# Attention with a second, small attention beside it: three small products moved into the next head's key unit

## The chip, the cores and the metric

The kernel runs on one core of one Trainium2 chip. The metric is the time of one execution on the device in microseconds (us); lower is better. Before the change three timed runs gave 3564.54, 3567.18 and 3567.50 us, so the median is 3567.18 us. One further execution was profiled; its own time stands in the table below.

The engines are named as the profile names them: PE is the matrix engine (TensorE), PEld its loading of weights, DVE the vector engine, ACT the scalar engine, POOL the general engine (GpSimd), SP the engine that issues transfers.

## The reference

One step of a two-layer decoder with 1024 prompt tokens and 8 sample sequences of 8 new tokens each (64 sample tokens), model width 1024. Layer 0 is a gated delta rule with an MLP, layer 1 a differential attention with an MLP. The change lies in the attention of layer 1. Per head it computes, cut to what matters:

```
s = concat([einsum("bqhmd,bkhmd->bhmqk", q, k) for k in keys]) * 64 ** -0.5   # m: two maps
p = softmax(where(mask, s, min))
a = p[:, :, 0] - lam * p[:, :, 1]                                             # maps combined
o = sum(einsum("bhqk,bkhe->bqhe", a_i, v_i) for a_i, v_i in zip(parts, values))
o = rmsnorm(o, subln) * (1 - lam_init)
```

There are 8 heads. For the prompt, keys and values are those of the prompt itself. For the samples they are 256 cached positions per sequence, fetched by a page table, and the 8 new ones.

## The kernel before

**Number formats.** Large projections are made in three products: each weight slab is split into a high and a low part (w_hi, w_lo), the input likewise (x_hi, x_lo), and hi*hi, lo*hi and hi*lo are added up in one PSUM bank (line 1896 in the attention).

**Order of work.** Each engine runs a program that is written out by hand; semaphores tie the engines together. Nothing reorders instructions on an engine: where PE waits, all that is behind it waits too. The attention loops over 8 heads (`over_heads`): heads 0, 1, 6 and 7 are written out, heads 2 to 5 are a loop of two rounds over two heads. Head h of the attention also makes keys, queries and values of head h+1 ("units"): three slabs (k, q, v), each in three column groups of 364, 364 and 360 tokens, so nine units per head, each of 8 x 3 = 24 products. Their products are put between the steps of attention of head h. Head 7 has no such units.

**One head on PE**, in order: cached keys are transposed, the head's keys and values are turned to token order, the sample tile's scores are made in PSUM bank 4 (lines 2064 to 2068), then the scores of prompt tile 0 (`scores`, lines 1929 to 1936). Then PE waits for `b_sv` (the sample softmax) and `b_vc` (values copied out of PSUM by ACT) and makes three products at line 2076: the probabilities of the 64 samples for both maps (`sample_probs`, 128 rows) times the tile `combine`, which holds for each sample and map the reciprocal of the softmax sum (for the second map with a factor that carries lambda); so the two maps are combined and transposed at once, into PSUM bank 5. Then follow the scores of tile 1, the first key unit of the next head (bank 7), the transpose of tile 0's combined probabilities (`probs_transpose`, line 1948), the second key unit (bank 5), and so on up to tile 7. The sample tile's values are multiplied much later (`values`, line 1968, 32 products of 8 columns and one more), behind the scores of tile 5.

**What leads to the three products.** DVE takes the maximum of the sample scores (line 2493) and negates it, ACT makes the exponentials and their sum (line 2276), DVE takes the reciprocal, multiplies it and makes `combine` (lines 2498 to 2502).

**What follows from them.** ACT copies bank 5 to `sample_probs_t` (lines 2305 and 2306) and releases `b_sc`. In ACT's program these copies stand behind the exponentials of tile 0 and ahead of those of tile 1 (line 2288). The transpose of tile 0 waits for `b_sc`, since the second key unit writes bank 5 again.

Of the kernel before, what the change touches and what calls it, by code (L numbers as in the profile page):

```python
# [23 lines left out]
P = 128  # L24
D = 1024
KC = D // P
SEQ = 1024
NB, NQ = 8, 8
NS = NB * NQ
# [88 lines left out]
def program(nc, x_prompt, x_sample, cache_k, cache_v, page_table, state_delta, state_conv,  # L118
# [43 lines left out]
    PS = nc.alloc_psum_tensor("ps", [P, 8, 512], F32)  # L162
# [101 lines left out]
    def tile_width(t):  # L264
        return P if t < SEQ // P else NS
# [1442 lines left out]
    SPB = mem.tensor("sample_probs", [P, PAST + NS])  # L1708
    CM = mem.tensor("combine", [P, NS])
# [22 lines left out]
    b_un = Steps(nc, "kqv_unit_products", 6)  # L1732
# [19 lines left out]
    b_sv = Steps(nc, "sample_softmax", 5)  # L1752
    b_se = Steps(nc, "sample_exp")
    b_sa = Steps(nc, "sample_combined")
# [21 lines left out]
    def att_slab(j, a, s):  # L1776

        return Slab(N_ATT + 6 * j + 3 * a + s) if isinstance(j, int) else Slab(N_ATT + 3 * a + s, 6, j)
# [113 lines left out]
    def unit_products(s, bank, g, ks):  # L1892

        for k in ks:
            for t, (w, x) in enumerate(((WH, XH), (WH, XL), (WL, XH))):
                mm = nc.tensor.matmul(PS[:, bank, 0:WIDTH[g]], w[s.slot][:, k, :], x[:, k, g * GRP:g * GRP + WIDTH[g]],  # L1896
                                      start=(k == 0 and t == 0), stop=(k == KC - 1 and t == 2))
        return mm
# [16 lines left out]
    def scores(pe, h, a, i):  # L1915

        K, Q = KS[a]
        d = slice((i % 4) * P, (i % 4 + 1) * P)
        queries = [Q[map_rows(m), i * P:(i + 1) * P] for m in range(2)]
        for m in range(2):  # L1920
            if 2 <= i < 4:
                pe.wait_ge(b_ex.sem, b_ex.at(h, 2 * (i - 2) + m + 1))
            elif i >= 4:
                pe.wait_ge(b_ex.sem, b_ex.at(h, 2 * (i - 1) + m + 1))
        for c in range(i // 4 + 1):
            n = min(i * P - 512 * c, 512)
            if n > 0:
                for m in range(2):
                    nc.tensor.matmul(PS[:, score_bank(i, m) + c, 0:n], queries[m],  # L1929
                                     K[map_rows(m), 512 * c:512 * c + n], start=True, stop=True)  # L1930
        for m in range(2):
            nc.tensor.matmul(PS[:, score_bank(i, m) + i // 4, d], queries[m], K[map_rows(m), i * P:(i + 1) * P],
                             start=True, stop=False)
        for part in range(2):
            for m in range(2):
                mm = nc.tensor.matmul(PS[:, score_bank(i, m) + i // 4, d], IDH[map_rows(m), part, :],
                                      MDH[map_rows(m), part, :], start=False, stop=part == 1)
                if part == 1:
                    mm.then_inc(b_s.sem, 1)

    def probs_transpose(pe, h, i):
        pe.wait_ge(b_av.sem, b_av.at(h, 4 * i + 4))
        if i > 0:
            pe.wait_ge(b_tc.sem, b_tc.at(h, i))
        else:
            pe.wait_ge(b_sc.sem, b_sc.at(h))
        for t in range(i + 1):
            mm = nc.tensor.transpose(PS[:, 4 + t // 4, (t % 4) * P:(t % 4 + 1) * P], PB[i % 2][:, 0, t * P:(t + 1) * P],
                                     IDENT[:, :])
        mm.then_inc(b_tt.sem, 1)  # L1950

    def values(pe, h, p):

        i = out_tile(p)
        if p > 0:
            pe.wait_ge(b_oc.sem, b_oc.at(h, 2 * p))
            pe.wait_ge(b_on.sem, b_on.at(h, 2 * p - 1))
        else:
            pe.wait_ge(b_on.sem, b_on.at(h, 0))
        if i < NT:  # L1960
            pe.wait_ge(b_tc.sem, b_tc.at(h, i + 1))
            for t in range(i + 1):
                mm = nc.tensor.matmul(PS[:, 6, 0:P], VT[:, t, :], PT[i % 2][:, t, :], start=(t == 0), stop=(t == i))  # L1963
        else:
            pe.wait_ge(b_vin, 16 * NB * NPG * (h + 1))
            for n in range(NB * NPG):
                b = n // NPG
                nc.tensor.matmul(PS[:, 6, b * NQ:(b + 1) * NQ], CP[:, n, :], PTS[:, n % NPG, b * NQ:(b + 1) * NQ],
                                 start=(n == 0), stop=False, skip_group_check=True)
            mm = nc.tensor.matmul(PS[:, 6, 0:NS], VT[0:NS, NT, :], PTS[0:NS, 2, :], start=False, stop=True,  # L1970
                                  skip_group_check=True)
        mm.then_inc(b_pv.sem, 1)

    def out_sum(pe, h, p):
        pe.wait_ge(b_oc.sem, b_oc.at(h, 2 * p + 2))
        i = out_tile(p)
        w = tile_width(i)
        mm = nc.tensor.matmul(PS[:, 6, SUMS:SUMS + w], ONES[:, :], SQO[p % 2][:, 0:w], start=True, stop=i == NT)  # L1978
        if i < NT:
            mm = nc.tensor.matmul(PS[:, 6, SUMS:SUMS + w], SC[:, i, 3, 0:1].to_broadcast([P, P]), IDENT[:, :],  # L1980
                                  start=False, stop=True)
        mm.then_inc(b_os.sem, 1)
# [29 lines left out]
    def att_tensor(pe):  # L2012
# [3 lines left out]
        def body(j, a):  # L2016
            h = 2 * j + a
# [21 lines left out]
            for g in range(3):  # L2039
                for x in range(3):  # L2040
                    u = 3 * g + x
                    w = tile_width(u)
                    mm = nc.tensor.transpose(PS[0:w, g, x * P:(x + 1) * P], K[:, u * P:u * P + w], IDENT[:, :])
# [6 lines left out]
            for g, bank in enumerate((3, 7, 5)):  # L2050
                if bank == 5:
                    pe.wait_ge(b_pc.sem, b_pc.at(h))
                for x in range(3):
                    u = 3 * g + x
                    w = tile_width(u)
                    mm = nc.tensor.transpose(PS[0:w, bank, x * P:(x + 1) * P], VR[:, u * P:u * P + w], IDENT[:, :])
# [6 lines left out]
            for b in range(NB):  # L2063
                nc.tensor.matmul(PS[:, 4, 0:PAST], QZ[:, b * P:(b + 1) * P],
                                 KCT[:, NPG * b:NPG * (b + 1), :].rearrange("p n c -> p (n c)"),
                                 start=(b == 0), stop=(b == NB - 1))
# [2 lines left out]

            pe.wait_ge(b_kc.sem, b_kc.at(h))  # L2070
            scores(pe, h, a, 0)
            pe.wait_ge(b_sv.sem, b_sv.at(h))
            pe.wait_ge(b_vc.sem, b_vc.at(h))
            for c in range(3):
                w = P if c < 2 else NS
                mm = nc.tensor.matmul(PS[0:w, 5, c * NS:(c + 1) * NS], SPB[:, c * P:c * P + w], CM[:, :],
                                      start=True, stop=True)
            mm.then_inc(b_sa.sem, 1)

            if last:  # L2080
                for i in range(NT):
                    if i + 1 < NT:
                        scores(pe, h, a, i + 1)
                    if i >= 2:
                        out_sum(pe, h, i - 2 if i <= 4 else i - 1)
                    if i == 4:
                        values(pe, h, SAMPLE_AT)
                    probs_transpose(pe, h, i)
                    if i == 4:
                        out_sum(pe, h, SAMPLE_AT)  # L2090
                    if i >= 1:
                        values(pe, h, i - 1 if i <= 3 else i)
                return

            k, q, v = (att_slab(j, a + 1, s) for s in range(3))

            scores(pe, h, a, 1)
            pe.wait_ge(w_lo.sem, w_lo.at(k.n))
            unit_products(k, 7, 0, range(KC)).then_inc(b_un.sem, 1)
            probs_transpose(pe, h, 0)  # L2100
            unit_products(k, 5, 1, range(KC)).then_inc(b_un.sem, 1)

# [65 lines left out]
            values(pe, h, 7)  # L2168

        over_heads(pe, body)  # L2170
        out_sum(pe, H - 1, NT - 1)
        values(pe, H - 1, NT)
# [538 lines left out]
```

## Time and profile before

| | |
|---|---|
| median of three timed runs | 3567.18 us |
| profiled execution, own time | 3563.38 us |
| its span, first to last instruction | 3561.5 us |
| mean granted clock of PE | 0.964 |
| PE busy | 3319.5 us, 93% of the span |
| DVE, ACT, POOL busy | 43%, 32%, 17% |

The table is read so: PE is busy in nearly all of the span and the others are far from it, so time goes where PE stands idle or runs at a lower clock. An idle stretch of PE is listed in the profile with the instruction of another engine that ended it. The granted clock is 1.0 at 2.4 GHz and 0.5 at 1.2 GHz.

### The profile page before, as it was taken

To read this page: it belongs to the slowest core of one execution; us is meant where nothing else is said; L and a number is where in the kernel's file an instruction comes from. 1 tells how busy PE (TensorE), PEld (TensorE's weight loads), DVE (VectorE), ACT (ScalarE), POOL (GpSimd) and SP (SyncE) were. 2 spreads that over 40 slices of the span, in tenths; PEclk is the share of its full clock that TensorE was granted. 3 is DMA by queue.
4 is the path that set the end of the run, shared out by engine and by line. 5 is a ranking of instruction groups with operands and counts; after the bars stand their busy time and mean duration, and the time that the engine had idled before them with its cause. 6 is when DMAs were issued, how large, how long until landed. Compare 5 with 4: busy or idle time off the path is not lost. (4 is left out here: it accounts for less than half of the span.)

```text
span 3561.5 us, 59942 instructions
## 1 busy us (share of the span) xinstructions
PE 3319.5 (93%) x23951; PEld 3173.1 (89%) x23951; DVE 1517.7 (43%) x2295; ACT 1133.5 (32%) x2096; POOL 616.1 (17%) x421
## 2 busy tenths in 40 slices
PE   5899888988879999999998899999989999999998
PEld 4888878887869999999998788888879999999998
DVE  2555555545536222222233455555557322222222
ACT  3443444344431311111113344444452311111111
POOL 0212222123202311111112000000001311111110
PEclk7999999999979999999999899999999999999999
DMA  2010110011001111111111222222211111111111
GB/s 87 24 32 26 32 32 26 26 32 37 20 25 42 48 43 47 42 42 48 48 42 53 55 58 57 60 59 60 61 44 42 42 42 48 48 42 47 43 44 67
DMA packets 255566, 157.90 MB, mean 44 GB/s; under 512 B 10017, under 2 KB 252083, under 8 KB 255283
## 3 DMA queue, kind: packets, MB, share of 16 engines
q1 hardware_dynamic: 255306, 154.08, 15.1%
q8 instruction: 208, 3.41, 0.4%
q14 instruction: 52, 0.42, 0.0%
HBM read 133.39 MB, written 18.42 MB: 43 GB/s over the span
## 5 line engine op out<-in xcount | busy, mean ns | idle before, releaser
L203 PE MATMUL ps<-x_hi,w_hi 128*128 128x364 f32 (+1 forms) x2304 | 545.6, 345 | 19.2 <-DVE w_lo L193 12.0
L203 PE MATMUL ps<-x_lo,w_hi 128*128 128x364 f32 (+1 forms) x2304 | 510.8, 330 | 0.0
L203 PE MATMUL ps<-x_hi,w_lo 128*128 128x364 f32 (+1 forms) x2304 | 508.2, 329 | 0.0
L193 DVE TENSOR_TENSOR w_lo<-w_raw,w_hi 128x1024 fp32r<-128x1024 f32 x200 | 287.3, 1436 | 469.7 <-ACT w_hi L189 469.6
L189 ACT ACTIVATE w_hi<-w_raw 128x1024 fp32r<-128x1024 f32 x200 | 211.7, 1058 | 809.6 <-PE ps L203 594.7
L183 POOL TENSOR_TENSOR w_raw<-w_raw,params 128x1024 f32<-128x1024 f32 x120 | 239.7, 1998 | 1268.7 <-DMA w_raw<-in_w_in_a 447.5
L203 PEld LDWEIGHTS ps<-x_hi,w_hi 128*128 128x128 f32 x2304 | 397.2, 190 | 47.8 <-DVE w_lo L193 13.7
L203 PEld LDWEIGHTS ps<-x_lo,w_hi 128*128 128x128 f32 x2304 | 401.8, 189 | 0.0
L203 PEld LDWEIGHTS ps<-x_hi,w_lo 128*128 128x128 f32 x2304 | 401.2, 189 | 0.0
L1636 DVE TENSOR_TENSOR acc<-ps,acc 128x1092 f32<-128x1092 f32 x128 | 165.6, 1294 | 435.3 <-PE ps L203 435.3
L203 PE MATMUL ps<-hidden_hi,w_hi 128*128 128x364 f32 (+1 forms) x1536 | 339.2, 329 | 0.0
L203 PE MATMUL ps<-hidden_hi,w_lo 128*128 128x364 f32 (+1 forms) x1536 | 338.4, 328 | 0.0
L203 PE MATMUL ps<-hidden_lo,w_hi 128*128 128x364 f32 (+1 forms) x1536 | 338.3, 328 | 0.0
L1656 POOL TENSOR_TENSOR hidden_lo<-tmp,hidden_hi 128x1092 fp32r<-128x1092 f32 x64 | 162.9, 2545 | 798.7 <-ACT hidden_hi L1605 798.7
L203 PEld LDWEIGHTS ps<-hidden_lo,w_hi 128*128 128x128 f32 x1536 | 266.4, 189 | 0.0
L203 PEld LDWEIGHTS ps<-hidden_hi,w_hi 128*128 128x128 f32 x1536 | 266.2, 188 | 0.0
L203 PEld LDWEIGHTS ps<-hidden_hi,w_lo 128*128 128x128 f32 x1536 | 266.0, 188 | 0.0
L1603 ACT ACTIVATE tmp<-tmp 128x1092 f32<-128x1092 f32 x64 | 71.6, 1118 | 417.2 <-DVE tmp L1625 417.2
L1625 DVE SCALAR_TENSOR_TENSOR tmp<-ps,rstd 128x1092 f32<-128x1092 f32 x64 | 82.9, 1296 | 244.3 <-PE ps L203 236.0
L1896 PE MATMUL ps<-x_hi,w_hi 128*128 128x364 f32 (+1 forms) x504 | 177.7, 352 | 4.2 <-DVE mix L2402 4.0
L1896 PE MATMUL ps<-x_lo,w_hi 128*128 128x364 f32 (+1 forms) x504 | 167.2, 332 | 0.0
L1896 PE MATMUL ps<-x_hi,w_lo 128*128 128x364 f32 (+1 forms) x504 | 166.9, 331 | 0.0
(365 smaller groups left out, 5165.2 us busy)
## 6 DMA issues: line engine op xcount, KB each, us to landing
w_raw<-in_w_up SPq DMA_DIRECT2D x64, 512.0 KB, 4.0
w_raw<-in_w_down SPq DMA_DIRECT2D x64, 512.0 KB, 3.4
w_raw<-in_w_in_a SPq DMA_DIRECT2D x32, 512.0 KB, 4.4
w_raw<-in_w_kv SPq DMA_DIRECT2D x16, 512.0 KB, 3.8
cache_pages<-in_cache_k SPq DMA_DIRECT2D x128, 64.0 KB, 1.9
cache_pages<-in_cache_v SPq DMA_DIRECT2D x128, 64.0 KB, 1.9
x_in<-in_x_prompt SPq DMA_DIRECT2D x8, 512.0 KB, 4.4
state_sample<-in_state_delta SPq DMA_DIRECT2D x8, 512.0 KB, 4.2
```

The source lines that it names most:

```text
L183: nc.gpsimd.tensor_tensor(RAW[s.slot][:, :, :], RAW[s.slot][:, :, :], gain(g).unsqueeze(2).to_broadcast([P, KC, P]), ALU.mult).then_inc(w_ ...
L189: nc.scalar.activation(WH[s.slot][:, :, :], RAW[s.slot][:, :, :], ACT.Copy).then_inc(w_hi.sem, 1)
L193: nc.vector.tensor_tensor(WL[s.slot][:, :, :], RAW[s.slot][:, :, :], WH[s.slot][:, :, :].bitcast(F32), ALU.subtract).then_inc(w_lo.sem, 1)
L203: mm = nc.tensor.matmul(PS[:, bank + g, 0:WIDTH[g]], wt, x[:, k, g * GRP:g * GRP + WIDTH[g]], start=(k == 0 and t == 0), stop=(k == chunks ...
L1603: nc.scalar.activation(t, t, ACT.Square).then_inc(self.hid.sem, 1)
L1625: nc.vector.scalar_tensor_tensor(grouped(TMP[up][:, :]), banks(3 * op), 0.0, grouped(RSTD[:, :]), ALU.max, ALU.mult).then_inc(self.free.se ...
L1636: nc.vector.tensor_tensor(grouped(ACC[:, m, :]), banks(3 * ((op + a) % 2)), grouped(ACC[:, m, :]), ALU.add).then_inc(self.free.sem, 1)
L1656: nc.gpsimd.tensor_tensor(HID[par][1][:, s, :], TMP[up][:, :], HID[par][0][:, s, :].bitcast(F32), ALU.subtract).then_inc(self.lo.sem, 1)
L1896: mm = nc.tensor.matmul(PS[:, bank, 0:WIDTH[g]], w[s.slot][:, k, :], x[:, k, g * GRP:g * GRP + WIDTH[g]], start=(k == 0 and t == 0), stop= ...
```

## The change

Two edits in the PE program of the attention. The three products and their wait for `b_sv` become a function, `sample_combine`; the wait for `b_vc` stays ahead of it. In the last head the function is called where the products stood. In heads 0 to 6 it is called after 5 of the 8 steps of the next head's first key unit, that is behind the scores of tile 1 and 15 of the unit's 24 products. No instruction is added or removed apart from the place of the waits; the programs of the other engines are as before.

```
             scores(pe, h, a, 0)
-            pe.wait_ge(b_sv.sem, b_sv.at(h))
             pe.wait_ge(b_vc.sem, b_vc.at(h))
-            for c in range(3):
-                w = P if c < 2 else NS
-                mm = nc.tensor.matmul(PS[0:w, 5, c * NS:(c + 1) * NS], SPB[:, c * P:c * P + w], CM[:, :],
-                                      start=True, stop=True)
-            mm.then_inc(b_sa.sem, 1)
+
+            def sample_combine():
+                pe.wait_ge(b_sv.sem, b_sv.at(h))
+                for c in range(3):
+                    w = P if c < 2 else NS
+                    mm = nc.tensor.matmul(PS[0:w, 5, c * NS:(c + 1) * NS], SPB[:, c * P:c * P + w], CM[:, :],
+                                          start=True, stop=True)
+                mm.then_inc(b_sa.sem, 1)
 
             if last:
+                sample_combine()
                 for i in range(NT):
...
             scores(pe, h, a, 1)
             pe.wait_ge(w_lo.sem, w_lo.at(k.n))
-            unit_products(k, 7, 0, range(KC)).then_inc(b_un.sem, 1)
+            unit_products(k, 7, 0, range(0, 5))
+            sample_combine()
+            unit_products(k, 7, 0, range(5, KC)).then_inc(b_un.sem, 1)
             probs_transpose(pe, h, 0)
```

On PE in head 1, at the place that the products leave: `combine` and `sample_probs` are the operands of the three products, `k_odd` and `q_odd` those of the scores; the semaphores waited for are in brackets.

```order
 L1932 MATMUL ps<-k_odd,q_odd 128x128
 L1936 MATMUL ps<-diag_mask_halves_bf_178,ident_halves_bf_177 128x128 x4
-L2076 MATMUL ps<-combine,sample_probs 128x64 [waits v_token_copied,sample_softmax]
-L2076 MATMUL ps<-combine,sample_probs 128x64
-L2076 MATMUL ps<-combine,sample_probs 64x64
-L1929 MATMUL ps<-k_odd,q_odd 128x128 x2
+L1929 MATMUL ps<-k_odd,q_odd 128x128 [waits v_token_copied]
+L1929 MATMUL ps<-k_odd,q_odd 128x128
 L1932 MATMUL ps<-k_odd,q_odd 128x128 x2
 L1936 MATMUL ps<-diag_mask_halves_bf_178,ident_halves_bf_177 128x128 x4
```

The scores of tile 1 now follow those of tile 0 at once and wait only for the copied values (`v_token_copied` is `b_vc`); the wait for the sample softmax is gone from here.

On PE in head 1, at the place that they come to: the products of `x_hi` and `x_lo` with the weights are the next head's first key unit, in bank 7.

```order
 L1896 MATMUL ps<-x_lo,w_hi_54 128x364
 L1896 MATMUL ps<-x_hi,w_lo_56 128x364
+L2078 MATMUL ps<-combine,sample_probs 128x64 [waits sample_softmax]
+L2078 MATMUL ps<-combine,sample_probs 128x64
+L2078 MATMUL ps<-combine,sample_probs 64x64
 L1896 MATMUL ps<-x_hi,w_hi_54 128x364
 L1896 MATMUL ps<-x_lo,w_hi_54 128x364
```

The three products, with the wait for the sample softmax, now stand between the 15th and the 16th product of the unit, and nine products of the unit follow them before the transpose of tile 0.

## Rows read from the trace of the kernel before

**Rows 1.** The profile's page, busy time of each engine over the span.

```profile
PE 3319.5 (93%) x23951; PEld 3173.1 (89%) x23951; DVE 1517.7 (43%) x2295; ACT 1133.5 (32%) x2096; POOL 616.1 (17%) x421
```

**Rows 2.** Windows, the eight heads: stretch, length, busy per engine, granted clock, DMA, GB/s.

```profile
1980.00:2665.00 685.00, 642.02 (x4305) 574.54 (x4303) 378.15 (x802) 320.05 (x851) 40.52 (x19) 0.93 0.21 57
```

**Rows 3.** Waits of PE in that stretch: who for whom, total us, times, longest.

```profile
PE ps L2076 <- DVE combine L2502: 12.9, 8, 1.7
...
PE ps L1948 <- DVE probs L2489: 0.8, 1, 0.8
```

**Rows 4.** Timeline, head 0: start, duration us, engine, line, instruction, count, [idle before].

```profile
2001.76 0.28 PE L1936 MATMUL ps<-diag_mask_halves_bf,ident_halves_bf 64*128 64x128 bf16 x4
...
2003.30 0.25 DVE L2502 TENSOR_SCALAR combine<-stacked_ident,softmax_scalars 128x64 f32<-128x64 f32 x1
...
2003.61 0.92 PE L2076 MATMUL ps<-combine,sample_probs 128*128 128x64 f32 x6 [1.57 <-DVE combine L2502]
...
2004.46 0.49 PE L1929 MATMUL ps<-k_even,q_even 64*128 64x128 f32 x4
2004.56 0.28 ACT L2305 ACTIVATE sample_probs_t<-ps 128x128 f32<-128x128 f32 x1 [0.99 <-PE ps L2076]
...
2004.74 0.20 ACT L2306 ACTIVATE sample_probs_t<-ps 64x64 f32<-64x64 f32 x1
...
2005.01 0.28 PE L1936 MATMUL ps<-diag_mask_halves_bf,ident_halves_bf 64*128 64x128 bf16 x4
...
2005.21 0.43 PE L1896 MATMUL ps<-x_hi,w_hi 128*128 128x364 f32 x1
...
2006.04 0.47 ACT L2288 ACTIVATE probs<-ps,softmax_scalars 128x256 f32<-128x256 f32 x1 [1.10 <-DVE softmax_scalars L2474]
...
2009.13 0.33 PE L1896 MATMUL ps<-x_hi,w_lo 128*128 128x364 f32 x1
...
2009.30 0.27 PE L1948 MATMUL ps<-ident,probs 128*128 128x128 f32 x1
...
2009.33 0.41 PE L1896 MATMUL ps<-x_hi,w_hi 128*128 128x364 f32 x1
...
2009.58 0.33 PE L1896 MATMUL ps<-x_lo,w_hi 128*128 128x364 f32 x1
...
2010.45 0.48 DVE L2489 SCALAR_TENSOR_TENSOR probs<-probs,softmax_scalars 128x256 f32<-128x256 f32 x1
```

**Rows 5.** Timeline, head 7's three products; and head 0's transpose of tile 1.

```profile
2619.57 0.92 PE L2076 MATMUL ps<-combine,sample_probs 128*128 128x64 f32 x6 [1.57 <-DVE combine L2502]
...
2018.50 0.38 PE L1948 MATMUL ps<-ident,probs 128*128 128x128 f32 x2
```

**Rows 6.** Windows from the three products to the transpose of tile 0, heads 0 and 1.

```profile
2003.60:2009.30 5.70, 5.69 (x43) 5.42 (x44) 1.89 (x8) 2.35 (x7) 0.00 (x0) 1.00 0.61 166
2090.80:2098.10 7.30, 7.28 (x44) 7.01 (x44) 1.89 (x8) 2.35 (x7) 0.00 (x0) 0.77 0.57 157
```

**Rows 7.** Timeline, head 1: the three products and the transpose of tile 0.

```profile
2090.82 0.92 PE L2076 MATMUL ps<-combine,sample_probs 128*128 128x64 f32 x6 [1.57 <-DVE combine L2502]
...
2098.06 0.27 PE L1948 MATMUL ps<-ident,probs 128*128 128x128 f32 x1
```

**Rows 8.** Timeline, sample values to the transpose of tile 6: heads 1 and 5.

```profile
2130.02 3.81 PE L1968 MATMUL ps<-sample_probs_t,cache_pages 128*128 128x8 f32 x32
...
2156.26 0.93 PE L1948 MATMUL ps<-ident,probs 128*128 128x128 f32 x7
...
2484.85 3.65 PE L1968 MATMUL ps<-sample_probs_t,cache_pages 128*128 128x8 f32 x32
...
2508.33 0.93 PE L1948 MATMUL ps<-ident,probs 128*128 128x128 f32 x7
```

**Rows 9.** Windows behind the sample values of head 1, columns as in Rows 2.

```profile
2130.00:2133.00 3.00, 3.00 (x29) 3.00 (x28) 1.60 (x6) 2.46 (x6) 0.00 (x0) 1.00 0.17 23
2134.00:2143.00 9.00, 8.60 (x35) 6.21 (x35) 3.91 (x5) 3.68 (x10) 0.00 (x0) 0.50 0.30 86
```

## The prediction

> **What bounds the kernel now.** First the page's busy times: PE is busy in 93% of the span, DVE in 43%, ACT in 32% [rows 1]. So the time is that of PE's own queue, and a change on PE is worth what it takes out of that queue. Next, windows over the eight heads, the only stretch that the change touches: 642 of 685 us busy at a mean granted clock of 0.93 [rows 2]. Two things can be won there: some 43 us without work, and the clock. Third, the list of PE's waits in that stretch: its longest entry is just the wait that the change moves, 12.9 us in 8 waits of up to 1.7 us, by the three products on the vector engine's `combine` [rows 3]. Fourth, the timeline around that wait in one head, to see what stands next to it [rows 4]. Last, windows behind it in several heads, for the clock [rows 6].
>
> **The wait, and what covers it.** In head 0 the last score products of tile 0 start at 2001.76, the three products at 2003.61, since `combine` is made at 2003.30 to 2003.55; then the products take 0.85 (2003.61 to 2004.46), the scores of tile 1 take 0.75 (2004.46 to 2005.21), and the key unit begins [rows 4]. In the new order the scores of tile 1 come 0.20 behind 2001.76 (that is the step from the last score products of tile 1, 2005.01, to what follows, 2005.21), at 1.96. They end, and the unit begins, at 1.96 + 0.75 = 2002.71. The unit's 24 products start over 2005.21 to 2009.13, so one takes 3.92 / 23 = 0.17; fifteen take 2.56 and end at 2005.27. `combine` is good for a start at 2003.61. The cover is therefore larger than the wait by 1.66 us, and the wait goes in full. It is covered by work that had to be done anyway.
>
> Per head the rows give 1.57 as the idle time, and 1.57 to 1.66 in the others. Head 7 has no unit and keeps its own, 1.57 [rows 5]. So seven heads give 12.9 - 1.57 = **11.3 us**. From start to start the gap is 1.85 - 0.20 = 1.65 in head 0, so 11.3 is a little low if anything; I keep it.
>
> **What is late next.** The products would start at 2005.27 instead of 2003.61. Behind them on PE are nine products of the unit and then the transpose of tile 0, which waits for ACT's copies of the result. ACT's copies start 0.95 behind the products' start (2004.56 - 2003.61) and end 1.33 behind it (2004.74 + 0.20 - 2003.61) [rows 4], at 2006.60. PE reaches the transpose 0.85 + 9 x 0.17 + 0.09 (next part) = 2.47 behind the products' start, at 2007.74, against 2009.30 before. So the copies have 1.1 us to spare, and the transpose comes 1.56 earlier, which agrees with the wait.
>
> ACT's program is in order: it now stands at those copies until 2006.60, and behind them are queued the exponentials of tile 1, which started at 2006.04 [rows 4]; they come 0.6 us later in time, although PE is 1.6 earlier. They feed DVE's combining of tile 1 (ended at 2010.93) [rows 4], which feeds the transpose of tile 1 at 2018.50 [rows 5]: 7.6 us to spare, of which 0.6 + 1.6 = 2.2 are used. ACT's split of the next query slab stands behind those exponentials, and is later by the same 0.6; it too is wanted only behind the transpose of tile 1. SP and POOL issue nothing that waits for these products. I take this as free.
>
> **What splitting the unit costs.** A unit that is broken by other products has a slow first product behind the break: 2009.33 to 2009.58, 0.25 against 0.17 [rows 4]. That is one more break in seven heads: 7 x 0.08 = **0.6 us**. The three products themselves cost what they cost before. The trace does not show them inside a unit; they could be cheaper, with their weights loaded beside other products (at the very best all of the 0.85 goes, -6.0 in seven heads), or dearer by a second break (+0.6). The nearest row is the transpose that stands between two units, and costs one break; I take that.
>
> **The clock.** From the start of the three products to the transpose of tile 0 the same work takes 5.69 in head 0 (2003.61 to 2009.30) [rows 4] and 7.24 in head 1 (2090.82 to 2098.06) [rows 7]. The windows say why: the granted clock is 1.00 in the one, 0.77 in the other [rows 6]; part of head 1's stretch runs at 1.2 GHz. Of the seven heads three (0, 4, 6) are like head 0 and four (1, 2, 3, 5) like head 1, slower by 1.47 to 1.57. Before the fall PE stood idle for 1.57 us in a run of short products. With the idle time gone, scores and unit follow each other without a gap, as in the middle of a head where the clock holds. I take it that the fall goes with the wait: 4 x 1.55 = **6.2 us**. The bounds are 0 (the falls stay or come elsewhere) and 6.2.
>
> The Trainium skill ("TensorE: Matmul & The Clock Gate", section "HAM oscillation — how this bites in real kernels") lays falls of this clock to idle gaps between bursts of matmuls, and all its cases are longer than this wait; by it alone the four falls would have another cause and the 6.2 would stay lost. That is the first rival below.
>
> There is a second place per head where the clock falls without any idle time: during the sample values, 32 products of 8 columns, PE is busy all the time at 1.00, and behind them it runs at 0.50 [rows 9]. So short products do it too, and a removed wait need not restore the clock. These later falls differ between heads with no difference in the work: from the sample values to the transpose of tile 6 it takes 26.24 in head 1 and 23.48 in head 5 [rows 8], the longest and the shortest of seven whose mean is 24.78. The change shifts every head in time, so it will deal these falls out anew. If all seven were as the shortest, 7 x 1.30 = 9.1 less; if all as the longest, 7 x 1.46 = 10.2 more. The middle is nothing, and four executions of the kernel before lie within 4.1 us of each other (3563.38 to 3567.50), which says that such redealing usually comes to a few us. I take 0, and +-4 as the usual range.
>
> **The sum.** -11.3 + 0.6 - 6.2 = -16.9 us. Against the profiled execution's own 3563.38 (span 3561.5 and 1.9 around it) that is 3546.5. The median of the timed runs is 3.8 above that execution; a forecast for a median adds the same difference, 3567.18 - 16.9 = **3550.3 us**.
>
> **Rivals.**
>
> *The clock does not come back.* The four falls stay, or new ones appear behind the moved products. For it: the sample values' fall without idle time. Against it: the fall in four heads starts right behind the wait, and the short products that stay take only some 2 us between longer ones. Then -11.3 + 0.6 = -10.7: 3556.5 us.
>
> *The later falls get longer.* All seven as in head 1: -16.9 + 10.2 = -6.7: 3560.5 us. For it: nothing in the work tells the heads apart. Against it: it needs all seven at the worst.
>
> *The wait only moves.* The change doesn't do what it says: `combine` comes too late for the new place, or ACT's copies too late for the transpose. From 1.66 us later for the one or 1.1 for the other it would begin to show, and all of it would be back 1.6 us further. Against it: both margins are read from the same chain in rows. Then +0.6: 3567.8 us.
>
> *ACT becomes the pace, slower than before.* ACT stands at the copies, and everything behind them in its queue, tile 1's exponentials first, comes 0.6 late; if each head's transpose of tile 1 waits for that, it stands 0.6 later than before in place of 1.6 earlier: 7 x 0.6 + 0.6 = +4.8, and a wait there takes the clock along in all seven heads in place of four, 3 x 1.55 = +4.7. Together +9.5: 3576.7 us. It decides only from 7.6 us of delay on, and 2.2 are in sight.
>
> **How the numbers follow.** Chances: the forecast 0.60, the clock that does not come back 0.22, the longer later falls 0.09, the moved wait 0.05, ACT's pace 0.04. What the measurement can tell from no change is about 0.2%, 7.1 us, so faster means under 3560.1. The forecast is there nearly always; the second case, 3556.5 +- 4, in four of five; the third in less than half. That gives 0.60 + 0.18 + 0.04 = 0.82 faster; the rest of these two and the moved wait 0.14 same; 0.04 slower. The range reaches down to the forecast with the usual redealing of the falls and part of the cheaper products (-16.9 - 4 - 3: 3543), and up to the edge of the second case (3556.5 + 4: 3560.5, taken as 3560). The slowest cases and the tail of the best are left out.
>
> **What the profile after would show.** Right: in the list of PE's waits the entry on `combine` falls from 12.9 to about 1.6, in head 7 alone; the scores of tile 1 start 0.2 behind those of tile 0; the granted clock is 1.00 from there to the transpose of tile 0 in all seven heads; that stretch, from tile 0's last score products to tile 0's transpose, goes from 7.54 in head 0 to about 6.0, and is as long in every other head. PE's transposes show no new wait on ACT's copies or on DVE. Wrong: an idle time of PE ahead of the moved products or of the transpose of tile 0; a clock under 1.00 in the first key unit; a transpose of tile 1 that waits for DVE; or the saved time given back behind the sample values, by stretches at half clock longer than those of before.

## The result, and the profile after

| | before | after |
|---|---|---|
| timed runs, first session | 3564.54 to 3572.01 us (4) | 3536.79 to 3543.65 us (4) |
| median | 3567.34 us | 3537.32 us |
| profiled execution, own time | 3563.38 us | 3543.65 us |
| mean granted clock in it | 0.964 | 0.967 |

The ratio is 0.9927 (95% interval 0.9915 to 0.9939): faster, by 30 us between the medians and by 22 to 30 us by the interval, which is 0.6 to 0.85%. The forecast was 16.9 us less, 3550.3 us, with a range that ended at 3543. The direction was right, the size was not. The two profiled executions differ by only 19.7 us, so the timed runs and the profiles do not agree either; most of the experiments are about that.

PE's waits in the stretch of the heads, of the kernel after: who waited for whom, us in total, times, longest.

```profile
PE ps L1978 <- ACT o_tile_squared L2210: 7.9, 12, 2.1
...
PE ps L2078 <- DVE combine L2507: 1.7, 1, 1.7
PE ps L1948 <- DVE probs L2494: 1.6, 1, 1.6
```

The wait for `combine` has shrunk from 12.9 us in eight heads [rows 3] to 1.7 in one, head 7. No new wait has come: the transposes (line 1948) wait for the copies nowhere, and their one wait for DVE is in head 7, where the kernel before had it too, at 0.8 us [rows 3].

The timeline of head 0 of the kernel after (start, duration, engine, line, instruction), to be laid beside [rows 4]:

```profile
2001.96 0.28 PE L1936 MATMUL ps<-diag_mask_halves_bf,ident_halves_bf 64*128 64x128 bf16 x4
2002.07 0.44 PE L1929 MATMUL ps<-k_even,q_even 64*128 64x128 f32 x4
...
2002.78 0.43 PE L1896 MATMUL ps<-x_hi,w_hi 128*128 128x364 f32 x1
...
2003.50 0.25 DVE L2507 TENSOR_SCALAR combine<-stacked_ident,softmax_scalars 128x64 f32<-128x64 f32 x1
...
2005.37 0.81 PE L2078 MATMUL ps<-combine,sample_probs 128*128 128x64 f32 x6
...
2006.11 0.43 PE L1896 MATMUL ps<-x_hi,w_hi 128*128 128x364 f32 x1
2006.22 0.28 ACT L2310 ACTIVATE sample_probs_t<-ps 128x128 f32<-128x128 f32 x1 [2.45 <-PE ps L2078]
2006.39 0.33 PE L1896 MATMUL ps<-x_lo,w_hi 128*128 128x364 f32 x1
2006.39 0.20 ACT L2311 ACTIVATE sample_probs_t<-ps 64x64 f32<-64x64 f32 x1
2006.50 0.46 ACT L2293 ACTIVATE probs<-ps,softmax_scalars 128x256 f32<-128x256 f32 x1
...
2007.73 0.27 PE L1948 MATMUL ps<-ident,probs 128*128 128x128 f32 x1
```

`combine` is ready at 2003.75, and the products want it at 2005.37: 1.6 us of cover to spare, as worked out. The copies end 1.22 us behind the products' start, and the transpose comes 2.36 behind it. The scores of tile 1 follow those of tile 0 after 0.11 us, not 0.20, and the three products take 0.74 inside the unit, not 0.85; both are small gains that the forecast left out.

Windows from the sample scores to tile 0's transpose in heads 0, 1 and 6 of the kernel after, and their sum over all seven (stretch, length, busy of PE, PEld, DVE, ACT, POOL, granted clock, DMA, GB/s):

```profile
2001.50:2007.70 6.20, 6.20 (x54) 5.86 (x53) 3.64 (x17) 2.80 (x13) 0.00 (x0) 1.00 0.58 158
2086.30:2092.50 6.20, 6.20 (x54) 5.87 (x53) 3.64 (x17) 2.77 (x13) 0.00 (x0) 1.00 0.81 227
...
2513.40:2519.60 6.20, 6.20 (x54) 5.87 (x53) 3.63 (x17) 2.77 (x13) 0.00 (x0) 1.00 0.74 208
sum 43.40, PE 43.40 PEld 41.04 DVE 25.95 ACT 19.44 POOL 0.00; mean PE 6.20 PEld 5.86 DVE 3.71 ACT 2.78 POOL 0.00
```

The clock is 1.00 in every one of the seven, and PE is busy in all of the 6.20. The kernel before had the clock at 0.77 to 0.80 in four heads: in head 1 [rows 6], and in heads 2, 3 and 5, from the three products on:

```profile
2180.60:2189.00 8.40, 8.34 (x50) 7.88 (x51) 2.91 (x14) 2.73 (x8) 0.00 (x0) 0.80 0.55 151
2268.70:2277.00 8.30, 8.28 (x49) 7.86 (x50) 2.67 (x12) 2.73 (x8) 0.00 (x0) 0.79 0.46 126
...
2445.50:2454.00 8.50, 8.37 (x50) 8.09 (x51) 2.85 (x13) 2.75 (x9) 0.00 (x0) 0.80 0.47 127
```

Below, "first stretch" is what these windows hold: from the last product of the sample scores to tile 0's transpose, summed over heads 0 to 6. "Rest" is from there to the next head's sample scores, summed likewise. Both are read from the start times in each kernel's timeline. A "fall" is a stretch in which the granted clock goes from 1.0 to 0.5.

### The profile page after: what moved, and what is told of

Its sections match the earlier page's. It is cut to its first block and busy times, and to the rows that moved or that the text cites. A ratio compares the mean times of both kernels' runs of the same rounds, so it can differ in the third digit from the quotient of the medians.

```text
span 3541.8 us, 59935 instructions
## 1 busy us (share of the span) xinstructions
PE 3308.3 (93%) x23951; PEld 3163.5 (89%) x23951; DVE 1521.3 (43%) x2295; ACT 1131.9 (32%) x2096; POOL 613.5 (17%) x421
```

## The experiments

Each was timed in rounds against the kernel before on the same chip, apart from three (`before_p1`, `before_p2`, `before_p3`) that are one profiled execution each.

**The same kernels again.** No edit. First the changed one:

> The changed kernel once more, unaltered, in five rounds against the kernel before, with a fresh profile. Open is why the timed medians differ by 30 us where the two profiled executions differ by 19.7. Theory P (where in time the falls of the clock land differs from execution to execution, by several us): the fresh profile again shows the seven waits and the falls behind them gone, 19 us shorter from tile 0's scores to tile 0's transpose, and its own time differs from 3543.65 by up to 7 us through half-clock stretches elsewhere; the ratio lies between 0.9915 and 0.9950. Theory Q (the change shortens something else too, outside that stretch): the fresh profile shows a part of some 10 us missing in another stretch of the heads, with the clock at the same level.

> The changed kernel unaltered, as the measure for the others of this call, and for a third profile. From tile 0's sample scores to tile 0's transpose 43.4 us in seven heads, no fall there; the rest of the seven heads between 547 and 553; ratio to before 0.991 to 0.993.

Then the kernel before:

> The kernel before, unaltered, for a second profile: the first one's own time (3563.38) may not be typical of where its clock falls. Theory 1 (the clock's share behind the wait was read from a mild execution): the first key unit has falls in five to seven of the seven heads, and the stretch from the sample scores to tile 0's transpose sums to more than 62.35 us. Theory 2 (that share is right, four heads, 62 to 63 us, and what the change gained more than 19 us lies in shorter half-clock stretches behind the sample values): the rest of the seven heads sums to more than the 553.6 of the first profile and the 548 to 552 of the changed ones.

> The same once more, a third profile of the kernel before. Theory 1: over 62.35 us from the sample scores to tile 0's transpose, the rest near 553. Theory 2: 62 to 63 us there, the rest over 553.6.

> The kernel before, for a fourth profile. From the sample scores to tile 0's transpose the three profiles so far have 62.35, 63.93 and 66.94 us in seven heads, against 56.2 at the full clock; the rest 553.6, 554.1 and 549.1. Expected between 62 and 67 and between 549 and 554.

Ratios of the changed kernel: 0.9917 (0.9898 to 0.9936) and 0.9925 (0.9908 to 0.9941); medians 3531.96 against 3562.67, and 3536.73 against 3564.75. In all later sessions the 50 timed executions of the kernel before lie between 3555.84 and 3573.25, over 17 us; the four on which the forecast leaned lay within 4.1. The profiles (all in us):

| | first stretch | rest | own time |
|---|---|---|---|
| before, first profile | 62.35 | 553.6 | 3563.4 |
| before_p1 | 63.93 | 554.1 | 3567.5 |
| before_p2 | 66.94 | 549.1 | 3560.0 |
| before_p3 | 62.29 | 556.0 | 3565.3 |
| after, first profile | 43.39 | 552.1 | 3543.7 |
| after_again | 43.41 | 548.2 | 3539.3 |
| after_third | 43.41 | 549.7 | 3538.9 |

Of the kernel before, the mean is 63.9 and 553.2; of the changed one 43.4 and 550.0. So 20.5 us go in the first stretch, and 3.2 in the rest, where the spread is larger than the difference. Theory P of `after_again` holds: the stretch is 19 us shorter, as in the first pair, and the ratio lies in its range. Theory Q's missing 10 us elsewhere are not there. `after_third` came as expected in all its numbers. Theory 1 of `before_p1` is right in part: there the first stretch has five falls in place of four, and in `before_p2` five with two of double length, but `before_p3` has four again. Theory 2's longer rest is not there in `before_p2`. The rest of `before_p3`, 556.0, lies over the 549 to 554 that were expected. How a fall looks that costs twice as much, in windows over the first stretch of heads 0, 2, 3 and 5 of `before_p2`:

```profile
1997.60:2007.10 9.50, 7.93 (x54) 7.29 (x53) 3.73 (x17) 3.66 (x13) 0.00 (x0) 0.82 0.60 167
...
2172.80:2180.80 8.00, 6.34 (x54) 5.83 (x53) 3.88 (x17) 3.78 (x13) 0.00 (x0) 1.00 0.67 184
2261.00:2272.10 11.10, 9.45 (x54) 8.69 (x53) 3.82 (x17) 3.77 (x13) 0.00 (x0) 0.69 0.46 128
...
2438.60:2449.70 11.10, 9.45 (x54) 8.70 (x53) 3.82 (x17) 3.76 (x13) 0.00 (x0) 0.69 0.47 127
```

The same instructions take 8.0 us without a fall, 9.5 with one, and 11.1 where the clock stays at 1.2 GHz for longer. Which heads have which differs from one profiled execution to the next.

**The wait filled, nothing moved.** Into the kernel before, between tile 0's scores and the wait for the sample softmax, in heads 0 to 6:

```
             scores(pe, h, a, 0)
+            pe.wait_ge(b_vc.sem, b_vc.at(h))
+            if not last:
+                pe.wait_ge(w_lo.sem, w_lo.at(att_slab(j, a + 1, 0).n))
+                kk = att_slab(j, a + 1, 0)
+                for n in range(9):
+                    nc.tensor.matmul(PS[:, 7, 0:GRP], WH[kk.slot][:, n % KC, :], XH[:, n % KC, 0:GRP],
+                                     start=True, stop=True)
             pe.wait_ge(b_sv.sem, b_sv.at(h))
-            pe.wait_ge(b_vc.sem, b_vc.at(h))
```

The waits for the copied values and for the weights now stand ahead of the nine products.

> The kernel before, its order kept, but PE is kept busy in the wait: nine extra products of the first key slab (9 x 0.17 = 1.5 us, results overwritten by the unit) stand between the scores of tile 0 and the wait for the sample softmax, in heads 0 to 6. The wait of 1.57 to 1.66 us is thus filled and nothing is saved of it. Theory 1 (the falls of the clock in the first key unit come from the idle time): granted clock 1.00 from the three products to tile 0's transpose in all seven heads, -6.2 us plus up to 0.7 for a break, so about 3561. Theory 2 (they come from the short products around it, or from where in time the head lies): clock still about 0.8 in some four of the seven heads, 3567 to 3568.

It is 17 us faster than the kernel before though PE does more work: 3545.80, ratio 0.9949 (0.9935 to 0.9963, so 13 to 23 us). In the list of PE's waits only head 7's, which was not filled, is left:

```profile
PE ps L2082 <- DVE combine L2508: 1.7, 1, 1.7
```

Windows over the first stretch of heads 0 and 1, and the sum of seven:

```profile
2001.20:2009.10 7.90, 7.90 (x62) 7.27 (x61) 3.73 (x17) 3.67 (x13) 0.00 (x0) 1.00 0.68 185
2086.10:2094.00 7.90, 7.90 (x62) 7.29 (x62) 3.73 (x17) 3.67 (x13) 0.00 (x0) 1.00 0.67 185
...
sum 55.70, PE 55.70 PEld 50.99 DVE 26.58 ACT 26.10 POOL 0.00; mean PE 7.96 PEld 7.28 DVE 3.80 ACT 3.73 POOL 0.00
```

PE is busy in all of it and the clock is 1.00 in all seven heads. Theory 1 holds for the cause: the falls in the key unit come with the idle time, for filling it takes them away. Its price failed: 17, not 6. Measured between starts, the first stretch is 56.2, or 7.98 to 8.07 a head, which is what the kernel before has in its heads without a fall (7.98 to 8.08). So the clock is worth 63.9 - 56.2 = 7.7 us there; the rest of this one profile is 548.3, which is 4.9 under the mean of before.

**The wait alone put back.** In the changed kernel the wait moves to where it was; the products stay in the unit:

```
             scores(pe, h, a, 0)
+            pe.wait_ge(b_sv.sem, b_sv.at(h))
             pe.wait_ge(b_vc.sem, b_vc.at(h))
...
             def sample_combine():
-                pe.wait_ge(b_sv.sem, b_sv.at(h))
```

> The changed kernel with the wait alone put back: PE waits for the sample softmax behind tile 0's scores, as before the change, but the three products stay in the middle of the key unit. Theory 1 (the gain is the wait of 11 to 13 us plus the clock that falls with it, some 17 us as the filled wait measured, together about 28): the time goes back to that of the kernel before, within 3 us, with falls of the clock in the first key unit in four or more of the seven heads. Theory 2 (a good part of the gain comes from the new place of the products itself, their weights loaded beside long products and no short products in a row): it stays 5 to 15 us below the kernel before, with fewer falls.

3557.09, ratio 0.9980 (0.9968 to 0.9991): some 7 us under the kernel before, 20 over the changed one in the same session. In the list of PE's waits of this kernel the old wait stands again, now ahead of tile 1's scores:

```profile
PE ps L1929 <- DVE combine L2507: 11.3, 7, 1.7
```

Windows over the first stretch of heads 0 and 1:

```profile
1996.30:2004.20 7.90, 6.33 (x52) 5.83 (x51) 3.72 (x17) 2.77 (x13) 0.00 (x0) 1.00 0.56 155
2083.40:2092.90 9.50, 7.92 (x53) 7.42 (x53) 3.73 (x17) 2.76 (x13) 0.00 (x0) 0.82 0.54 147
```

Its first stretch is 62.37, with falls in four heads (1 to 4), and its rest 552.4. So the wait alone brings back 20 of the 28 us that the change gave beside it (3564.75 - 3536.73). Theory 1 holds in the profile. In time it failed, by some 4 us beyond its 3, and the time lies in theory 2's 5 to 15. But theory 2's gain by the place of the products is not in the profile: in the heads without a fall the first stretch is 7.97 to 8.06, as before. The granted clock is on record for every timed execution; its mean is 0.9666 over the 12 of this kernel and 0.9642 over the 17 of the kernel before beside them. An estimate from these: 0.0024 x 3560 / 0.5 = 17 us less at 1.2 GHz, which cost up to half, 8.5 us. So the 7 us go with a better clock; why it is better is open.

**Other places for the products.** Directly behind tile 1's scores (`steps0`), and behind all 24 products of the unit (`steps8`), both edits in one cut; the remarks say which of the two has the added line:

```
             scores(pe, h, a, 1)
+            sample_combine()                                       # steps0
             pe.wait_ge(w_lo.sem, w_lo.at(k.n))
-            unit_products(k, 7, 0, range(0, 5))
-            sample_combine()
-            unit_products(k, 7, 0, range(5, KC)).then_inc(b_un.sem, 1)
+            unit_products(k, 7, 0, range(KC)).then_inc(b_un.sem, 1)   # both
+            sample_combine()                                       # steps8
```

> The changed kernel with the three products directly behind the scores of tile 1, ahead of the key unit: cover 0.75 us of a wait of 1.65. Theory 1 (the gain is cover of the wait, plus the clock that falls with idle time): about 0.9 us of wait stays in seven heads, 6.3 in all with head 7 some 8; the clock falls in fewer heads or none; against the kernel before -5.2 for the wait and 0 to -6.2 for the clock: 3556 to 3562, that is 8 or more slower than the changed kernel by the wait alone. Theory 2 (the clock's falls have another cause): -5.2 and four heads at 0.8: 3562.

> The changed kernel with the three products behind all 24 products of the unit: no wait ahead of them and no broken unit, but the transpose of tile 0 follows them at once and ACT's copies end 1.33 us behind their start, 0.85 of which the products themselves take. Theory 1: a new wait of 0.5 us or more on the copies ahead of tile 0's transpose in seven heads, +3.5, less 0.6 for the break that is gone; +3 against the changed kernel. Rival (the copies are quick enough or the clock falls behind the new wait): -0.6, or up to +3 + 7 x 1.5 = +13.

PE's waits in the one and the other:

```profile
PE ps L2078 <- DVE combine L2506: 8.7, 8, 1.7
```

```profile
PE ps L1948 <- ACT sample_probs_t L2310: 3.9, 7, 0.6
```

`steps0`: 3541.01, ratio 0.9936 (0.9919 to 0.9953), 9 over the changed kernel of the same session (3531.96). Of the wait 7 us stay in seven heads, 1.0 each. The first stretch is 50.9, 7.5 over the changed kernel, and is 7.22 to 7.31 in each of the seven heads, so none has a fall there. In this one profile, then, a wait of 1.0, one step later, did not take the clock down where one of 1.6 did in four or five of seven. That is what theory 1 said of the clock, and of the changed kernel, from which 8 or more were expected. Its forecast of 3556 to 3562 was too high by the same term as the prediction's: it too put at most 6.2 on the clock, where the mean granted clock of its six timed executions, 0.9687 against 0.9641 of the kernel before beside them, gives up to 16 by the estimate made for `wait_back`.

`steps8`: 3540.42, ratio 0.9936 (0.9922 to 0.9951). The copies end too late for the transpose, by 0.56 a head, as worked out. The first stretch is 47.1, 3.7 over the changed kernel, where +3 was expected; the medians differ by 8, and the 5 beyond the first stretch have no place in the profile, whose rest (550.9) is like the changed kernel's.

**The other place where the clock falls.** Two forms of an edit that breaks up the sample values with long products of the query slab's third unit, each on the kernel before and on the changed one. (The sample values are 16 products of 8 columns in the code, which the profile records as 32.) The long products are taken from one tile earlier, and DVE empties that unit one step later. `q_step` makes one step of the unit, three long products. The first form, cut to the main lines; it also moves the second key sum (`kq_sum`) ahead of tile 4's transposes. The second form has `n in (3, 6, 9, 12)` and `between(n // 3 - 1)`, and leaves the key sum behind tile 4's transposes:

```
             probs_transpose(pe, h, 3)
-            unit_products(q, 5, 2, range(4, KC)).then_inc(w_used.sem, 1)
...
+                if between is not None and n in (2, 5, 8, 11):
+                    between(n // 3)
...
-            values(pe, h, SAMPLE_AT)
+            values(pe, h, SAMPLE_AT, q_step)
...
                         normed(n, h + 1, 0)
-                        last_unit(1, 5)
...
+                    elif i == 4:
+                        last_unit(1, 5)
```

> The kernel before with the sample values' 32 short products no longer in one piece: the last four of the eight steps of the query slab's third unit (12 long products), which stood one tile earlier, are put between them, and the vector engine takes that unit out of PSUM one step later. This takes away the second place where the clock falls, and nothing of the change. If that works, the clock behind the sample values stays at 1.00 and the rest of each head shrinks from 77 to 80 us to about 75 to 76: some 20 us less in all, 3540 to 3546, with a smaller spread between executions; if the 12 long products are too few, the time stays at 3560 to 3567. A wait of a microsecond per head on the unit's removal would take 7 of it back.

> The changed kernel with the same edit. Theory 2 (the change is worth 19 us in its own stretch, and up to 10 more come from the falls behind the sample values, which differ between executions): with those falls out of the way, the two mixed kernels differ by 19 us, not by 28 to 30. Theory 1 (the change is worth 28 in its own stretch, the first profile of before was mild there): they differ by 28 still. Time: 3515 to 3525.

> The changed kernel with the sample values broken up by 12 long products, in a second form: the four pieces stand later (behind the 4th, 7th, 10th and 13th of 16 products), so that fewer short ones are left at the end, where two heads of the first form still fell, and the key sums stay behind tile 4's transposes, where they covered a wait. If the falls behind the sample values go and the waits are small: 75.5 per head in the rest, some 15 us under the changed kernel, 3515 to 3522. If the waits on the unit's removal and on the softmax scale take it back, as in the first form: the same time as the changed kernel.

> The kernel before with the sample values broken up in the second form: the partner that the second form lacks. Of the 27 us that the change is worth in timed runs, four profiles of before and three of the changed kernel show 20.5 from the sample scores to tile 0's transpose and only 3 in the rest of the heads. Theory 1 (what is left over lies in the falls behind the sample values, which are shorter, on average, where the key unit has no fall): with those falls nearly gone the two second forms differ by the stretch alone, 19 to 22 us, so this one runs at about 3541. Theory 2 (the stretch itself is worth more than the profiles show): they differ by 27 again, 3548.

> The changed kernel in the second form once more, on the same chip as its partner: 3515 to 3528 as before, a ratio to the kernel before of 0.986 to 0.990, and in the seven heads' first stretch 43.4 us.

Medians, first stretch and rest in us:

| | median | ratio to before | first stretch | rest |
|---|---|---|---|---|
| mix_before | 3548.28 | 0.9959 (0.9945 to 0.9974) | 65.42 | 534.0 |
| mix_after | 3531.60 | 0.9914 (0.9901 to 0.9928) | 43.40 | 545.2 |
| mix2_after | 3520.64 | 0.9878 (0.9859 to 0.9898) | 43.47 | 535.5 |
| mix2_before | 3536.01 | 0.9926 (0.9912 to 0.9940) | 62.29 | 526.7 |
| mix2_again | 3526.86 | 0.9900 (0.9884 to 0.9916) | 43.37 | 530.6 |

What the second form does, in the timeline of head 1 of mix2_again, and in a window behind the sample values:

```profile
2116.99 0.99 PE L1968 MATMUL ps<-sample_probs_t,cache_pages 128*128 128x8 f32 x8
2117.84 0.41 PE L1896 MATMUL ps<-x_hi,w_hi 128*128 128x360 f32 x1
2118.08 0.33 PE L1896 MATMUL ps<-x_lo,w_hi 128*128 128x360 f32 x1
2118.25 0.32 PE L1896 MATMUL ps<-x_hi,w_lo 128*128 128x360 f32 x1
2118.41 0.73 PE L1968 MATMUL ps<-sample_probs_t,cache_pages 128*128 128x8 f32 x6
```

```profile
2123.00:2145.00 22.00, 20.91 (x146) 18.14 (x146) 18.55 (x31) 13.21 (x30) 2.20 (x1) 1.00 0.30 79
```

The clock now holds behind the sample values, where the kernel before had 0.50 [rows 9]. In `mix_before` and `mix2_before` that is so in all seven heads, in `mix2_again` in six, in `mix_after` in five and in `mix2_after` in four. Between the two kernels of a form, in the same session, the first stretch again differs by 22.0 and 18.9. But the medians differ by 16.7 in the first form and by 9.2 in the second (`mix2_before` and `mix2_again`), and in the profiles the rest goes the other way: +11.2 and +4.0 on the changed side, which still had falls behind the sample values in two heads and in one, where the other side had none. So the theory of `mix2_before` that put 19 to 22 on the pair fell, and the one that put 27 fell further; in the first form the pair is nearer to `mix_after`'s theory 2 (19) than to its theory 1 (28). In time `mix_before` came 2 over its 3540 to 3546 and `mix_after` 7 over its 3515 to 3525, `mix2_before` 5 under the lower of its two, and `mix2_after` and `mix2_again` as expected.

The second form on the changed kernel beats both kernels: 3520.64 against the changed kernel's 3536.73 in the same session, 16 us, and 1.0 to 1.2% under the kernel before.

## Why the prediction was wrong in size

**The wait: right, a little low.** Forecast 11.3 less 0.6 for the broken unit, 10.7. Measured, from the filled kernel's first stretch to the changed kernel's, both without a fall: 56.2 - 43.4 = 12.8; the timed medians of the two, in one session, differ by 13.8 (3545.80 - 3531.96). The 2 us over the forecast are, in each of seven heads, the products, cheaper inside the unit (0.74 against 0.85), and the quicker passage to tile 1's scores (0.11 against 0.20), less a break of 0.11 for one of 0.08; and the idle time, which counted between starts is 0.08 more than the profile's entry.

**What is late next: right.** The copies have 1.1 us to spare (measured 2.36 - 1.22). Tile 1's exponentials come 0.26 later, counted from tile 0's last scores, where 0.6 was forecast, and nothing waits for them. `steps8` shows what the margin was worth: without it PE waits 0.56 a head.

**The clock: the step that failed.** "The bounds are 0 (the falls stay or come elsewhere) and 6.2." The cause was right: `fill` and `wait_back` show it. The size was not: the term of 4 x 1.55 = 6.2 us, taken as its own upper bound, measured 17 us (13 to 23) when the wait was filled and nothing else saved. The rows could not bound it, since they were one execution's. In three more profiles the first stretch lost 7.7 (five falls), 10.7 (five, two of them long) and 6.1 (four, as in the first) over the 56.2 of a full clock. The upper end should have been seven falls, 10.9, and more for long ones. Of the 17 us the profiles place 7.7 in the first stretch, as the mean of four; the account below says what is known of the others.

**The dealing out of the later falls: also too small.** "I take 0, and +-4 as the usual range." The +-4 rested on four executions within 4.1 us; the later ones lie over 17. The rest of the heads went from 553.2 to 550.0 in the original pair, but by +11.2 and +4.0 in the mixed pairs. That the falls behind the sample values differ with no difference in the work is what [rows 8] showed, and the bounds worked out from them, -9.1 to +10.2, should have set the range. Even so it would have ended at 3538 (3567.18 - 16.9 - 9.1 - 3), just over the measured 3537.3: the clock's own term was short.

**The rule on idle gaps.** The Trainium skill ("TensorE: Matmul & The Clock Gate", section "HAM oscillation — how this bites in real kernels") lays falls to idle gaps that are all longer than this wait; read so, as for the first rival, the falls had another cause. The runs go against that reading: a wait of 1.6 us took the clock down in four or five of seven heads, filling it brought the clock back, and putting it back alone took the clock down again in four. The wait here stands in a run of short products, and behind the sample values the clock fell with no wait at all.

**The account.** In the one session that timed all three, the medians are 3562.67 (before), 3545.80 (filled) and 3531.96 (changed): 16.9 us by the clock and 13.8 by the wait and the cheaper products. The profiles place less. Between the means of the timed executions lie some 27 us (3563.4 over all 54 of before, 3536.6 over all 16 of the changed kernel; 26.6 to 29.0 within single sessions). Of these, 12.8 are the wait and the cheaper products, 7.7 the clock in the first stretch, and 3.2 the rest, by the profiles. About 3 to 5 us have no place. The four and three profiled executions differ in their own times by 23.4 (3564.0 and 3540.6 in the mean), which their stretches account for in full; so what has no place belongs to executions without a trace. The granted clocks on record point to the clock: their means are 0.9642 over 50 timed executions of before and 0.9686 over 16 of the changed kernel, against 0.9653 and 0.9683 in the profiles. An estimate from these, worked out as for `wait_back`, gives up to 16.5 us for the clock in the timed executions and up to 12 in the profiles. Where in the kernel the difference lies is not shown. Whether the rest is shorter because the key unit has no fall, or by chance, is open as well: the five profiles of kernels with such falls and the original rest (before, four times, and `wait_back`) have 549.1 to 556.0, the six without (after three times, `fill`, `steps0`, `steps8`) 547.3 to 552.1, but the mixed pairs go the other way.

The 3550.3 of the forecast also stood on a median of three runs, 3567.18, which is 3.8 over the median of those 54 (3563.4). That error went the same way as the others: without it the forecast would have been 3546.5. Counted within the first session alone the base was right (3567.34), and the change is the larger for it, 30.0.

## What to carry to other kernels

A short wait of PE costs its own length and, where it lies among short products, it can cost the clock behind it; filling the wait with long products, the order kept, shows what the second is worth. The price of a falling clock must not be read from one profile: take several of the same kernel, and bound the price by all places falling. And long products put between short ones can hold the clock: the second form took 16 us off the changed kernel and 25 off the kernel before, as much as the wait itself or more; the first form took 15 off the kernel before and 0 to 5 off the changed one of other sessions.

## What the runs showed of the hardware

A kernel that does 63 more matrix products was 17 us faster, with these products standing where PE was idle. With the same instructions the first stretch of a head takes 8.0, 9.5 or 11.1 us by the clock alone, and the heads in which this happens change between executions of one program. Behind products of 8 columns in one piece the granted clock went to 0.50 in all seven heads of all seven profiles of the two kernels, though PE had been busy all the time (head 1 [rows 9]); with three products of 360 columns after every few of them it did so in none to three of the seven heads. A wait of 1.6 us among short products took the clock down in four or five heads of seven, one of 1.0 in none (one profile). Three products of 64 columns cost 0.74 us between long products and 0.85 between short ones.
